# A macaron encoder step on eight cores: part of the second stage's first norm and projection placed inside the first stage, and a third weight buffer for pairs 7 to 12

**Trace summary.** One profiled execution on the slowest core, in us unless ns is written; L12 is line 12 of the kernel. 1 busy time (PEld: TensorE's weight loads), 2 busy tenths in 40 slices (PEclk: granted clock), 3 DMA queues, 4 the chain that ended last, 5 costly groups with the idle time before them and its releaser, 6 DMA issues. The chain is left out here.

```text
span 1236.1 us, 23691 instructions; the slowest of 8 cores (1211.7 to 1236.1 us)
## 1 busy us (share of the span) xinstructions
PE 1177.0 (95%) x8850; PEld 1134.7 (92%) x8850; DVE 878.5 (71%) x1509; ACT 581.4 (47%) x1058; POOL 841.8 (68%) x595
## 2 busy tenths in 40 slices
PE   6999999999999999999999998999987999899997
PEld 6999999999999999999999998878876678889997
DVE  5955677878777967777777767678887633865665
ACT  4534444444444434444444444532254644656662
POOL 1688887898997499999999993521165302758872
PEclk8888888999999999999999999999998977989999
DMA  8222212222223133223322230103033124658872
GB/s 245 78 92 103 103 69 87 86 103 103 103 103 110 62 103 103 103 103 103 104 103 93 88 128 29 53 30 120 35 125 136 37 76 161 235 186 265 264 254 77
DMA packets 23730, 141.06 MB, mean 114 GB/s; under 512 B 3214, under 2 KB 4574, under 8 KB 8514
## 3 DMA queue, kind: packets, MB, share of 16 engines
q1 hardware_dynamic: 23618, 139.56, 33.0%
HBM read 137.68 MB, written 1.65 MB: 113 GB/s over the span
## 5 line engine op out<-in xcount | busy, mean ns | idle before, releaser
L574 POOL TENSOR_TENSOR f1w_lo<-f1raw,f1w_hi 128x512 fp32r<-128x512 f32 x224 | 322.7, 1441 | 67.2 <-ACT f1w_hi L453 51.6
L272 PE MATMUL f1ps<-f1xs_lo,f1w_hi 128*128 128x260 f32 x1248 | 360.3, 289 | 1.7 <-DVE f1ev L638 1.3
L274 PE MATMUL f1ps<-f1xs_hi,f1w_hi 128*128 128x260 f32 x1248 | 359.0, 288 | 0.0
L273 PE MATMUL f1ps<-f1xs_hi,f1w_lo 128*128 128x260 f32 x1248 | 358.5, 287 | 0.0
L1238 POOL TENSOR_TENSOR w_lo<-raw,w_hi 128x1024 fp32r<-128x1024 f32 (+1 forms) x78 | 196.5, 2532 | 207.3 <-ACT w_hi L1618 169.4
L574 POOL TENSOR_TENSOR f1w_lo<-f1ts,f1w_hi 128x512 fp32r<-128x512 f32 x160 | 230.8, 1443 | 52.8 <-ACT f1w_hi L453 43.2
L272 PEld LDWEIGHTS f1ps<-f1xs_lo,f1w_hi 128*128 128x128 f32 x1248 | 243.9, 195 | 2.9 <-issue 1.7
L273 PEld LDWEIGHTS f1ps<-f1xs_hi,f1w_lo 128*128 128x128 f32 x1248 | 244.1, 196 | 0.0
L274 PEld LDWEIGHTS f1ps<-f1xs_hi,f1w_hi 128*128 128x128 f32 x1248 | 244.1, 196 | 0.0
L272 PE MATMUL f1ps<-f1h_lo,f1w_hi 128*128 128x260 f32 x704 | 203.2, 289 | 4.8 <-DVE xT L650 4.7
L273 PE MATMUL f1ps<-f1h_hi,f1w_lo 128*128 128x260 f32 x704 | 202.2, 287 | 0.0
(11 more groups left out here) (344 smaller groups left out, 2160.6 us busy)
## 6 DMA issues: line engine op xcount, KB each, us to landing
raw<-in_w_stream SPq DMA_DIRECT2D x48, 1024.0 KB, 5.4
f1raw<-in_w_up SPq DMA_DIRECT2D x44, 1024.0 KB, 4.9
f1raw<-in_w_down SPq DMA_DIRECT2D x22, 1024.0 KB, 4.8
raw<-in_w_down SPq DMA_DIRECT2D x8, 896.0 KB, 5.5
xT<-in_x SPq DMA_DIRECT2D x16, 260.0 KB, 11.1
raw<-in_w_down SPq DMA_DIRECT2D x4, 1024.0 KB, 6.4
out_y<-x_own SPq DMA_DIRECT2D x4, 144.0 KB
out_kv<-kvT SPq DMA_DIRECT2D x1, 520.0 KB
```

The source lines that it names most:

```text
L272: nc.tensor.matmul(out, w_hi, x_lo, start=first, stop=False)
L273: nc.tensor.matmul(out, w_lo, x_hi, start=False, stop=False)
L274: return nc.tensor.matmul(out, w_hi, x_hi, start=False, stop=final)
L574: nc.gpsimd.tensor_tensor(slot(w_lo, j), source(j), slot(w_hi, j).bitcast(F32), ALU.subtract)\
```

**Old kernel.**

| what | us |
|---|---|
| median of 3 runs | 1230.46 |
| profiled execution, device time | 1238.27 |
| its span on the slowest core | 1236.1 |
| TensorE matmul busy (share of span) | 1177.0 (95%) |
| VectorE busy | 878.5 (71%) |
| GpSimd busy | 841.8 (68%) |
| ScalarE busy | 581.4 (47%) |
| mean granted TensorE clock, cores 0 to 7 | 0.942 to 0.981 |

**Reference program.**

```python
def half_ffn(x, g, w_up, w_down):
    a, b = jnp.split(rmsnorm(x, g) @ w_up, 2, axis=-1)
    return x + 0.5 * ((jax.nn.silu(a) * b) @ w_down)
...
    x = half_ffn(x, norm_ffn1, w_ffn1_up, w_ffn1_down)          # stage 1: 1024 + 16 tokens, width 1024, D_FF 2816
    h = rmsnorm(x, norm_mix)
    p = h @ w_in                                                # one projection: queries, keys, values, gates
    A = dsa_attend(...)     # index scores, top-k of the keys, softmax attention over them
    B = mlstm_chunk(...)    # matrix memory in chunks: scores S, state C, n, m
    x = x + (sigmoid(g_a) * (A @ w_ba) + sigmoid(g_b) * (B @ w_bb)) @ w_out
    x = half_ffn(x, norm_ffn2, w_ffn2_up, w_ffn2_down)
    y = rmsnorm(x, norm_final)
```

**Change tried.** Within stage 1 the squares of tokens 0 to 519 move from the first eight of the last sixteen steps into the groups of the second half, and with them their sums, the inverse and the root. During the last sixteen down steps VectorE, ScalarE and GpSimd make `full` and the high and low parts of the first 448 columns and of pair 0's weights, in memory that stage 1 no longer needs; behind the last down step TensorE runs the first tile of pair 0 over these columns, and the remaining sums, inverse and root come ahead of the end of the block. Stage 2 begins with the diagonals for the other columns and with the second tile. `xn`, `w_hi[0]` and `w_lo[0]` lie where stage 1 wrote them, and `S`, `admit` and others move below `xn`, so that the memory of the third weight buffer is also free for pairs 7 to 12; weights of these pairs are split two pairs ahead.

```diff
@@ -317,7 +329,9 @@
     AT = (1, 3, 0, 2)
     PLAIN_X = (0, 3, 2, 1)
     EDGE = STEP[0, "d", NG - 2]
-    NEXT_AT = len(STEPS) - 6
+    LAST_D = len(STEPS) - 16
+    NEXT_SQUARE_AT = [STEP[1, "d", 1 + k // 2] + 3 + 4 * (k % 2) for k in range(KT)]
+    NEXT_SUMS_AT, NEXT_DIAG_AT = STEP[1, "d", 6] + 1, STEP[1, "a", 8]
     SQUARE_AT = [STEP[0, "d", 1 + k // 2] + 3 + 4 * (k % 2) for k in range(KT)]
     SUMS_AT = STEP[0, "d", 6] + 1
     DIAG_AT = STEP[0, "a", 8]
...
@@ -482,14 +506,28 @@
                     m = (KT - 1) * h + k - 1
                     tok = slice(h * HT, (h + 1) * HT)
                     act.wait_ge(dn_ev, 8 * (NG * (h + 1) - 1) + k + 1)
-                    if k == 0:
-                        act.wait_ge(norm.sl_ok, 8)
-                    elif m >= 2:
+                    act.wait_ge(norm.sl_ok, 8)
+                    if k and m >= 2:
                         act.wait_ge(sum_ok, m - 1)
-                    else:
+                    if h and k:
                         act.wait_ge(hm_ok, 4 * 2 * NG)
-                    nc.scalar.activation(sq[:, m % 2] if k else K["acc"][:, tok], xT[:, k, tok], ACT.Square)\
+                    nc.scalar.activation((sq, ta1)[1 - h][:, m % 2] if k else K["acc"][:, tok], xT[:, k, tok], ACT.Square)\
                         .then_inc(sq_ok, 1)
+
+                def next_root(part, n):
+                    act.wait_ge(J.inv_ok, n)
+                    nc.scalar.activation(K["root"][:, part], K["inv"][:, part], ACT.Sqrt).then_inc(J.root_ok, 1)
+
+                def next_high(k):
+                    act.wait_ge(J.full_ok, k + 1)
+                    nc.scalar.activation(n_xn[:, k, 0, 0:HALF], n_full[k][:], ACT.Copy).then_inc(J.xh_ok, 1)
+
+                def next_weight(half):
+
+                    act.wait_ge(early[0][2], 16)
+                    act.wait_ge(lo_ok, COMBO[1, "d", NG - 1])
+                    part = slice(4 * half, 4 * half + 4)
+                    nc.scalar.activation(n_w_hi[:, part], early[0][0][:, part], ACT.Copy).then_inc(J.hi_ok, 1)
 
                 def late_square(k):
 
...
-                        nc.scalar.activation(K["root"][:, 0:EARLY], K["inv"][:, 0:EARLY], ACT.Sqrt)
+                    if s in NEXT_SQUARE_AT:
+                        square(0, NEXT_SQUARE_AT.index(s))
+                    if s == NEXT_SUMS_AT + 3:
+                        next_root(slice(0, EARLY), 1)
+                    x = s - LAST_D
+                    if 3 <= x < 3 + KT:
+                        next_high(x - 3)
+                    if x in (4, 6):
+                        next_weight(x // 2 - 2)
+                    if x >= KT:
+                        square(1, x - KT)
 
                 for k in range(KT):
                     act.wait_ge(x_in[k], 16)
...
                         split_hi(FREED[s])
                     rest(s)
+                nc.scalar.activation(K["spare"][:, 0:1], K["ones"][:, 0:1], ACT.Sqrt)
...
+
+                def next_low(k):
+                    pool.wait_ge(J.xh_ok, k + 1)
+                    nc.gpsimd.tensor_tensor(n_xn[:, k, 1, 0:HALF], n_full[k][:], n_xn[:, k, 0, 0:HALF].bitcast(F32), ALU.subtract)\
+                        .then_inc(J.xl_ok, 1)
+
+                pool.wait_ge(lo_ok, len(LAST))
+                for k in range(4):
+                    next_low(k)
+                for half in range(2):
+                    pool.wait_ge(J.hi_ok, half + 1)
+                    part = slice(4 * half, 4 * half + 4)
+                    nc.gpsimd.tensor_tensor(n_w_lo[:, part], early[0][0][:, part], n_w_hi[:, part].bitcast(F32), ALU.subtract)\
+                        .then_inc(J.w_lo_ok, 1)
+                for k in range(4, KT):
+                    next_low(k)
...
+
+                def next_full(k):
+                    dve.wait_ge(J.rms_ok, 1)
+                    dve.wait_ge(dn_ev, 8 * NG)
+                    v.scalar_tensor_tensor(n_full[k][:], xT[:, k, 0:HALF], K["g_mix"][:, k:k + 1], n_rms, ALU.mult, ALU.mult)\
+                        .then_inc(J.full_ok, 1)
 
                 def late_add(k):
 
...
-                        dve.wait_ge(next_mean, 1)
-                        v.reciprocal(K["inv"][:, 0:EARLY], K["mean"][:, 0:EARLY]).then_inc(next_inv, 1)
+                    if s - 2 in NEXT_SQUARE_AT[1:]:
+                        add_square(0, NEXT_SQUARE_AT.index(s - 2))
+                    if s == NEXT_SUMS_AT + 1:
+                        dve.wait_ge(J.sums_ok, 1)
+                        mean_squares(v, K, norm.ps_sums, ((slice(0, P), slice(0, EARLY)),), J.mean_ok)
+                        dve.wait_ge(J.mean_ok, 1)
+                        v.reciprocal(K["inv"][:, 0:EARLY], K["mean"][:, 0:EARLY]).then_inc(J.inv_ok, 1)
+                    if NEXT_DIAG_AT <= s < NEXT_DIAG_AT + EARLY:
+                        next_diagonal(s - NEXT_DIAG_AT)
+                    x = s - LAST_D
+                    if 2 <= x < 2 + KT:
+                        next_full(x - 2)
+                    if x > KT:
+                        add_square(1, x - KT - 1)
 
                 for k in range(1, KT):
                     dve.wait_ge(first_sq, k + 1)
...
+                dve.wait_ge(J.sums_ok, 2)
+                mean_squares(v, K, late_sums, ((slice(0, P), slice(EARLY, NTP)), (slice(0, DEC_SEQ), slice(NTP, NT))), J.mean_ok)
+                dve.wait_ge(J.mean_ok, 3)
+                v.reciprocal(K["inv"][:, EARLY:NT], K["mean"][:, EARLY:NT]).then_inc(J.inv_ok, 1)
...
-                    if s == NEXT_AT:
-                        pe.wait_ge(hm_ok, 4 * 2 * NG)
+                    if s == NEXT_SUMS_AT:
+                        pe.wait_ge(ad_ok, added(NG + 7, "b", 7))
                         pe.wait_ge(sum_ok, KT - 1)
-                        token_sums(nc, K, norm.ps_sums, range(EARLY)).then_inc(next_sums, 1)
+                        token_sums(nc, K, norm.ps_sums, range(EARLY)).then_inc(J.sums_ok, 1)
+                    if s == STEP[1, "a", 8]:
+                        pe.wait_ge(J.mean_ok, 1)
+                    if s == LAST_D + 1:
+                        pe.wait_ge(ad_ok, added(2 * NG - 1, "b", 7))
+                        pe.wait_ge(J.diag_ok, EARLY)
+                        nc.tensor.matmul(n_rms, K["ones"][:], n_diag[:, 0:HALF], start=True, stop=True).then_inc(J.rms_ok, 1)
                     if s == STEP[0, "a", 8]:
                         pe.wait_ge(norm.mean_ok, 4)
                     if kind == "d":
...
                         up(s, h, kind, g, m)
+                for k in range(KT):
+                    if k == 4:
+                        pe.wait_ge(sum_ok, 2 * (KT - 1))
+                        token_sums(nc, K, late_sums, range(EARLY, NT)).then_inc(J.sums_ok, 1)
+                    pe.wait_ge(J.w_lo_ok, k // 4 + 1)
+                    pe.wait_ge(J.xl_ok, k + 1)
+                    last = product3(nc, ps[:, 0, 0:HALF], n_w_hi[:, k, 0:P], n_w_lo[:, k, 0:P], n_xn[:, k, 0, 0:HALF],
+                                    n_xn[:, k, 1, 0:HALF], k == 0, k == KT - 1)
+                last.then_inc(J.seg_ok, 1)
...
+THIRD = 7
 STATE_AT = 6
 
...
-    WB = [q % 2 if q < MORE_W else (2, 0, 1)[(q - MORE_W) % 3] for q in range(len(PAIRS))]
+    WB = [q % 2 for q in range(len(PAIRS))]
+    WB[THIRD:ATTEND + 2] = [(2, THIRD % 2, 1 - THIRD % 2)[(q - THIRD) % 3] for q in range(THIRD, ATTEND + 2)]
+    for q in range(ATTEND + 2, MORE_W):
+        WB[q] = WB[q - 2]
+    WB[MORE_W:] = [(2, WB[MORE_W - 2], WB[MORE_W - 1])[(q - MORE_W) % 3] for q in range(MORE_W, len(PAIRS))]
     LAST_SEG = {g.pair: s for s, g in enumerate(SEGS)}
     FULL = ("index", "mk", "mv")
 
     DVE_BLOCKS = [4 if p == 2 else 0 if p < ATTEND + 4 else 2 if N_WIN + 2 <= p < N_WIN + N_BR + 2 else 4
                   for p in range(len(PAIRS))]
 
-    SPLIT_AT = [[q for q in range(2, len(PAIRS)) if q - (1 if q < MORE_W else 2) == p] for p in range(len(PAIRS))]
+    SPLIT_AT = [[q for q in range(2, len(PAIRS)) if q - (2 if q >= MORE_W or THIRD <= q < ATTEND + 2 else 1) == p]
+                for p in range(len(PAIRS))]
     lo_dve_count = np.cumsum([n > 0 for n in DVE_BLOCKS]).tolist()
     ORDER = []
     for p in range(len(PAIRS)):
...
+                for c in range(1, 3):
                     for k in range(KT):
-                        n = KT * c + k
+                        n = KT * (c - 1) + k
                         if n % 2 == 0:
 
                             pool.wait_ge(xh_ok, n + 1)
                             hi, lo, w = norm_parts(c, k)
                             g.tensor_tensor(lo, full[:, n % FULLS, 0:w], hi.bitcast(F32), ALU.subtract).then_inc(xl_pool, 1)
 
-                pool.wait_ge(xl_pool, 12)
-                pool.wait_ge(xl_dve, 12)
+                pool.wait_ge(xl_pool, KT)
+                pool.wait_ge(xl_dve, KT)
                 split_lo(1)
                 for p, (kind, x) in enumerate(PAIRS):
                     if p == 5:
...
                 def first_pair():
 
-                    spread(0)
-                    lo_done(pe, 0)
```

(107 more changed lines are left out.)

**Effect.** New time over old: 0.9857, so faster.

| | before | after |
|---|---|---|
| median, us | 1232.08 (5 runs) | 1208.93 (5 runs) |
| lowest and highest | 1223.87 to 1293.1 | 1207.08 to 1214.86 |
| spans of cores 4 to 7 in the profiled execution | 1211.7, 1215.5, 1216.2, 1222.5 | 1204.8, 1198.3, 1197.1, 1201.5 |

The ratio of the times is 0.9857 (95% interval 0.9810 to 0.9904): 17.6 us of 1232.08. It compares fast executions only, those in which no die ran over 1% longer than the other at a lower clock and whose time was within 1.5% of the kernel's fastest, and so it is not the quotient of the two medians. The forecast was 11.5 us. The gain is 1.4%, and the larger chance, 0.57, had been given to a change within 1%.

What follows compares the result with a forecast made beforehand. The prediction took TensorE, idle while waiting for other engines, to bound the kernel at both places changed. It summed 8.5 us at the seam and 3 us from the third buffer to 11.5 us off 1230.5: 1219 us, range 1211 to 1228.

Steps and rivals of the forecast that it cites:

- The stretch at the seam: Between stage 1's last down product and stage 2's first projection product: filling TensorE's idle time saves 8.5 us.
- Nothing new ends last: Last sixteen down steps: VectorE trades eight 0.69 us square-adds for eight 0.67 us gain products, within TensorE's 1.46 us step.
- The price of the idle time: At the seam: 9.8 us take the clock to 0.50, so the first products cost about 1.5 us more.
- The third buffer: Before the product at 945.95: a third weight buffer can remove a 4.20 us wait, gaining some 3 us.
- the distance pass: VectorE, not free before 947, still owes a reduction and this 2.24 us pass, limiting the third buffer's gain to some 3 us.
- The slower way: Stage 1's second half: extra ScalarE roots and squares hold up TensorE's result banks, about 1236 us; slower by over 1%, chance 0.04.

**Why the prediction was right in direction and too small.**

The forecast was 11.5 us off 1230.5: 8.5 from filling the seam, the passage from the last down product of stage 1 to the first pairs of the projection, and 3 from the third weight buffer. Measured were 17.6 us (ratio 0.9857, interval 0.9810 to 0.9904).

**The main cause is the filled seam.** Over all timed cores whose clock nothing else disturbed (mean granted clock 0.967 or more) and that were not late in the sense told further down, the mean span was 1214.0 us before, 1201.1 us with the changed seam and the two weight buffers of before, and 1201.2 us with the whole change. The stretch from the last down product to the second pair of weight tiles (pair 1) fell from 36.6 to 28.9 us on the cores compared. That the forecast of 11.5 us lies near the 12.8 us of a typical core is partly luck: the seam was taken 4.4 us too small and the third buffer 2.6 us too large.

**The stretch at the seam: right.** The prediction took the 9.8 us from the last down product to the first projection product, in which TensorE was idle for 2.50 and 3.23 us, and 1.5 us of half speed, left about 1 us at the seam and about 2 us behind it, and wrote 8.5 us; these terms add up to 8.3. Measured were 7.7 us in the stretch, with 0.38 and 0.33 us of waits left in it and 1.6 us for the second pair's weights at its end. Stage 1 also ended 1.9 us earlier (750.0, not 751.9): TensorE's waits for VectorE's down sums on core 5 fell from 4.4 us (9 times) to 3.0 us (3 times). The prediction had no term for this.

**"Nothing new ends last" on VectorE: wrong in the small.** The prediction traded adds of squares of 0.69 us for gain products of 0.67 us in the first eight of the last sixteen steps, and that came (0.67 us each). It left out the seven adds that stay in the last eight steps. Before, GpSimd idled beside them and an add took 0.69 us; now GpSimd makes low parts there and most take 1.04 us. With a down sum of 0.68 us ahead of it, a step costs VectorE 1.57 us where TensorE takes 1.46. VectorE falls behind and ends last, and TensorE waits 0.38 us for it. GpSimd was slowed as well: its last four low parts took 6.33 us beside these adds, the first four 4.50. It was done at 750.39 us, 0.4 us behind the start of the last down product and not 1.3 us ahead of it, and still in time. The rows of VectorE, first before, then after, core 5:

```profile
750.77 0.70 DVE L650 SCALAR_TENSOR_TENSOR xT<-f1ps,xT 128x520 f32<-128x520 f32 x1
751.38 0.69 DVE L669 TENSOR_TENSOR acc<-acc,f1sq 128x520 f32<-128x520 f32 x1
```

```profile
747.74 0.68 DVE L711 SCALAR_TENSOR_TENSOR xT<-ps,xT 128x520 f32<-128x520 f32 x1
748.35 1.04 DVE L730 TENSOR_TENSOR acc<-acc,f1sq 128x520 f32<-128x520 f32 x1
749.31 0.68 DVE L711 SCALAR_TENSOR_TENSOR xT<-ps,xT 128x520 f32<-128x520 f32 x1
749.92 1.04 DVE L730 TENSOR_TENSOR acc<-acc,f1sq 128x520 f32<-128x520 f32 x1
```

The Trainium skill, "GPSIMD Engine Reference", section "1. Specifications", lists GpSimd's SBUF interfaces as shared with VectorE, with contention for VectorE instructions that read two SBUF inputs. The add is of that kind, and its 0.69 us without and 1.04 us with GpSimd at work agree; the down sum, with one input in PSUM, kept its 0.68 us.

**The price of the idle time was under-sized, because half speed was counted only where it stood beside the gap.** The prediction gave it 1.5 us. In the kernel before, the clock fell again behind pair 1 (0.57 and 0.58 from 796 to 804 us on core 5), in a stretch where TensorE had short waits and many small transposes. This second fall is gone after the change, and pair 1 to the scores takes 20.6 us, not 25.0. That the idle seam and its clock were the cause, and not the work, is shown by the kernel before with 26 products of ones by ones in its idle seam and nothing else changed: its clock stayed at 1.00 in both places, the seam shrank by only 0.7 us, the stretch from pair 1 to the scores took 21.4 us, and the cores gained 3.6 us in the mean. So of the 12.9 us some 3.6 come with a busy seam alone; that the rest is the idle time taken away, with the 1.9 us in stage 1, is what is left over and no run of its own. The price of the second fall also shows inside the kernel before: four of its profiled cores did not have it and took 21.9 to 22.1 us for the stretch in which the four others took 24.7 to 25.2, so it costs some 3 us. Why a busy seam prevents a fall 35 us later isn't settled, and an idle one doesn't always bring it: it came on 11 of the 16 profiled cores with an idle seam and on none of the 24 with a filled one. The Trainium skill, "TensorE: Matmul & The Clock Gate", section "What's actually happening", says the gate follows how busy TensorE was recently; the first fall, behind an idle stretch, agrees; a stretch of 30.7 us at 0.50 with TensorE busy, told below, does not follow from it.

**The third buffer: right about the wait, wrong about what stood behind it.** The prediction saw 4.20 us of waiting for weights and put 3 us down as gain. The third buffer alone gave a typical core 0.4 us, and the kernel 0.9975 (0.9927 to 1.0024). The wait did go, and the stretch from the transposes of the attention keys to the state scores fell from 53.1 to 47.1 us; but the one from there to the up products of stage 3 grew from 131.8 to 136.7 us. TensorE arrived earlier at a product for which VectorE was not ready, and waited 4.4 us there (4.37 us in the whole change). The prediction had named the distance pass on VectorE as a bound, and left out the state weights behind it and the half speed that follows the new wait: this product took 3.78 us against 1.98 us for the same one before. TensorE in the whole change, core 5, and in the kernel before, core 0:

```profile
926.74 3.78 PE L1660 MATMUL ps<-kvT,aq 64*128 64x512 f32 x4 [4.37 <-DVE done_mark L1940]
```

```profile
953.30 1.98 PE L1553 MATMUL m_ps<-kvT,aq 64*128 64x512 f32 x4 [1.35 <-DVE done_mark L1838]
```

In addition, splitting two pairs ahead let ScalarE run into the load of the weights, 6.77 us at 884.04, with the evictions that the state update needs queued behind it; TensorE waited 4.8 us for these in all. ScalarE, after, core 5:

```profile
884.04 2.00 ACT L1724 ACTIVATE w_hi<-raw 128x1024 fp32r<-128x1024 f32 x2 [6.77 <-DMA raw<-in_w_stream]
885.95 0.58 ACT L1827 ACTIVATE vaug<-ps 128x512 f32<-128x512 f32 x1
886.43 0.92 ACT L1832 ACTIVATE kw<-ps,Gt 128x64 f32<-128x64 f32 x4
```

**What the prediction lacked altogether: the slowest core.** The time is that of the slowest of eight. In the kernels with two buffers for pairs 7 to 12, 34 of 284 undisturbed cores were late, by some 10 us, and the three such cores that were profiled each had a stretch of 30.7 us at clock 0.50 around 1000 us. With three buffers it was 0 of 108, with the seam changed or not. The mean over executions of the slowest undisturbed core (where at least four of the eight were undisturbed) was 1219.8 us before, 1209.0 with the changed seam alone, 1217.5 with the third buffer alone and 1206.1 with both. So the whole gains 13.7 us there, and the third buffer, which gives a typical core nothing, brings 2 to 3 of them. The rest of the 17.6 us is not shown to be the change's: in 8 of the 18 executions of the kernel before that its later comparisons use, the slowest core was a disturbed one, and their mean time was 1230.3 us; of the 5 after the change that was so in one, at 1214.86 us. The two ratios, 0.9914 (0.9865 to 0.9963) with the seam alone and 0.9857 (0.9810 to 0.9904) with both, overlap in their intervals and come from different sets of runs, so they don't give the buffer's share either.

Which event starts the long stretch isn't known. On the three profiled late cores it begins right behind a wait of 2.1 us for VectorE in the attention. Core 5 of the kernel before had that wait too and was not late, and so had core 5 of the kernel with the third buffer alone, so the wait is not what the buffer takes away. A kernel with this wait filled was not tried.

**The slower way, with ScalarE's squares and roots amid the silus holding up stage 1, did not come about**: stage 1 ended 1.9 us earlier than before, not later.

**What to carry to other kernels.**

Price an idle stretch of TensorE by its length plus the half-speed time that follows it, and look for half speed well behind it too; here filling the seam with real work took both away, and filling it with useless products only the second. Before removing a wait for one engine, add up what the next engine on the same path still owes: a 4.2 us wait here turned into one of 4.4 us. On many cores read the spans of all of them over several runs: a change can leave the typical core as it is and still go with fewer late ones, and part of a difference between slowest cores can be a disturbance that is not the change's.

**What the runs showed of the hardware that was not expected.**

TensorE stayed at clock 0.50 for 30.7 us although the windows show it busy for 10.00 of 10 us, on core 7 of the kernel before, while core 5 was at 0.50 for 6.8 us in the same code. An add of two SBUF tensors on VectorE, 128x520 f32, took 0.69 us with GpSimd idle and 1.04 us with GpSimd at work, and GpSimd's low parts of 128x448 beside it 1.58 us each, not 1.13. The distance pass (128x1024 with two SBUF inputs) took 2.24 us on core 0 before the change, with GpSimd splitting weights during its first half, and 1.21 us on core 5 after it with GpSimd idle. The clock fell a second time some 35 us behind an idle stretch, on 11 of 16 profiled cores, and on none of 24 where that stretch was filled.
